# One layer of a hybrid decoder on one core: four places where the order of work on VectorE, ScalarE and GpSimd is changed

### What is the reference?

```python
h = rmsnorm(x)                                   # one projection feeds three branches and the gates
h_ml = mlstm_chunkwise(q, k, v, i, f, C, n, m)   # 4 heads of 128, matrix memory
y_rw = rwkv7_branch(...)                         # 8 heads of 64, delta rule
y_xa = memory_attention(q, mem_k, mem_v)         # 4 heads into 256 memory tokens; samples have their own
x = x + (sigmoid(gates) * (branches @ w_branch)).sum(branch) @ w_out        # "the merge"
# PEER: two sets of 128 keys, 16384 experts, 8 heads, 16 experts of each head
eidx, gate = product_key_top16(rmsnorm(x) @ w_q, k1, k2)
act = gelu(u_tab[eidx] . x);  x = x + sum(gate * act * v_tab[eidx])
y = rmsnorm(x)
```

### What was edited?

1. In the first pass the 96 gate units are spread over 76 slots, not 82, and so end six slots earlier; the ranks are spread in two slots, and later steps of a tile's choice move one slot back. SyncE issues the first loads of the second pass before it waits for the gates' stores, and not after.
2. In the mLSTM the weighted keys of the next head are made ahead of its exponents, both ahead of the state's addition; one turned tile moves from behind the normalised output to between the two copies of the numerators.
3. The barrier before the merge goes. The sample values are copied by ScalarE after the first splits of the merge; the order of the buffers in the arena is changed so that nothing that is written then is still read. GpSimd starts the tiles of phase "G" when the sample probabilities are masked, and four of these tiles are turned between the splits.
4. At the merge's end TensorE sums the last two squared rows itself, where VectorE added them before.

```diff
     if t == "x":
-        return PART1[t] + (0, 0, 1, 1, 2, 4, 4, 4)[part]
-    return PART1[t] + (0, 0, 1, 2, 3, 5, 6, 7)[part]
-def spread_slot(t):
-    return part_slot(t, 4) + 1
+        return PART1[t] + (0, 0, 1, 1, 2, 4, 4, 5)[part]
+    return PART1[t] + (0, 0, 1, 2, 3, 6, 7, 8)[part]
+def spread_slot(t, i):
+    return part_slot(t, 4) + 1 + (i if t != "x" else 0)
+def exp_slot(t):
+    return spread_slot(t, 1) + 1
 def hots_slot(u):
-    return 36 + u * 82 // (8 * NEB)
+    return 36 + u * 76 // (8 * NEB)
...
+        GWH, GWL = [sb(n, [P, 2, DT, P], F32R, part) for n in ("GWH", "GWL")]
         SGB = sb("SGB", [P, 3, T], stack=part)
...
-        DH, DL, YH, YL = [sb(n, [P, DT, T], F32R, part) for n in ("DH", "DL", "YH", "YL")]
-        GWH, GWL = [sb(n, [P, 2, DT, P], F32R, part) for n in ("GWH", "GWL")]
+        YH, YL, DH, DL = [sb(n, [P, DT, T], F32R, part) for n in ("YH", "YL", "DH", "DL")]
...
-        PA, XM, PM, PAT, KB, VBM, at_a = carve(
+        PA, XM, PM, PAT, VBM, KB, at_a = carve(
...
@@ SyncE
-            for i in range(2):
-                sp.wait_ge(S(f"gw{i}"), 16 * GPARTS * ((NEB + 1 - i) // 2))
             for e in range(3):
                 load_raw(NK + e)
                 load_act(e)
                 if e == 0:
+                    for i in range(2):
+                        sp.wait_ge(S(f"gw{i}"), 16 * GPARTS * ((NEB + 1 - i) // 2))
                     load_gates(0, 0)
@@ GpSimd
             pool.wait_ge(S("out"), 144)
+            pool.wait_ge(S("masked"), MH + 1)
+            turn_tiles("G")
             barrier(pool, 2)
-            turn_tiles("G")
-            barrier(pool, 3)
@@ ScalarE
-            for h in range(MH):
-                ps = take(act, f"do{h}")
-                out_of(f"do{h}", BR[:, 8 + h, TP:T], ps[:, 0, 0:TS], ACT.Copy)
-            barrier(act, 2)
...
             weight_high(0)
+            act.wait_ge(S("out"), 144)
             for k in range(DT):
                 nc.scalar.activation(DH[:, k, :], HT[:, k, :], ACT.Copy).then_inc(S("dhi"), 1)
             branch_weight_high(0)
-            for k in range(4):
+            for k in range(8):
                 branch_high(k)
+            for h in range(MH):
+                ps = take(act, f"do{h}")
+                out_of(f"do{h}", BR[:, 8 + h, TP:T], ps[:, 0, 0:TS], ACT.Copy)
             for i in range(3 * DT):
                 weight_high(i + 1)
-                if i == 0:
-                    for k in range(4, 8):
-                        branch_high(k)
...
@@ TensorE
-            barrier(pe, 2)
...
+                        if n == 0:
+                            pe.wait_ge(ev[SLOT[f"do{MH - 1}"]], TURN[f"do{MH - 1}"] + 1)
                         project(f"gb{n}_{j}", lambda k: BR[:, 4 * j + k, :], 4)
...
-            over_rows(room("ms2"), HT[:, 0, :]).then_inc(mm, 1)
-            barrier(pe, 3)
+            ps = room("ms2")
+            over_rows(ps, HT[:, 0, :], True, False)
+            for n in (DT - 2, DT - 1):
+                pe.wait_ge(S("sq"), 7 + n)
+                ins = over_rows(ps, HT[:, n, :], False, n == DT - 1)
+            ins.then_inc(mm, 1)
+            barrier(pe, 2)
@@ VectorE, mLSTM
             values_by_sequence(0)
             exponents(0)
+            weighted_keys(0)
...
                 give(dve, dve.tensor_copy(NU[:, 0:4, :], ...), f"n{h}")
+                turn_tile("M")
                 ps = take(dve, f"m{h}")
...
                 tt(HH, HH, bc(s3, 2, P), sem=S("hnorm"))
-                turn_tile("M")
                 dve.wait_ge(S("kvt"), h + 1)
+                if h + 1 < MH:
+                    values_by_sequence(h + 1)
+                    weighted_keys(h + 1)
+                    exponents(h + 1)
                 cn = CN[:, h].rearrange("p a b -> p (a b)")
                 tt(cn, cn, KVT, ALU.add, S("cnew"))
-                if h + 1 < MH:
-                    values_by_sequence(h + 1)
-                    exponents(h + 1)
@@ VectorE, merge
-            barrier(dve, 2)
...
-                n, places = TILES["G"][1] - DT, 6 * DT
+                n, places = TILES["G"][1] - DT - 4, 6 * DT - 2
...
-            for k in range(4):
+            for k in range(8):
                 branch_rest(k)
+                if k % 2:
+                    turn_tile("G")
             for i in range(3 * DT):
                 weight_rest(i + 1)
-                if i == 0:
-                    for k in range(4, 8):
-                        branch_rest(k)
...
-            for n in (DT - 2, DT - 1):
-                dve.wait_ge(S("sq"), 6 + n + 1)
-                add_square(HT[:, 0, :], HT[:, n, :], n == DT - 1)
-            barrier(dve, 3)
+            barrier(dve, 2)
...
             def place_hots(t):
...
-                dve.wait_ge(S("eqx"), SEQ.index(t) + 1)
+                dve.wait_ge(S("eqx"), 2 * SEQ.index(t) + 2)
```

More of the change, by code:

```diff
@@ L556, in _ @@
                     sp.dma_start(W[:, i % NW, 0:nk, 0:wd], src).then_inc(wl[i % NW], 16)
-            sp.wait_ge(bar, 12)
+            sp.wait_ge(bar, 8)
             def load_raw(s):
@@ L1133, in _ @@
                 f(HT[:, n, :], XT[:, n, :], ACT.Square, S("sq"))
-            barrier(act, 3)
+            barrier(act, 2)
             table_for_root(HT[:, DT - 1, 0:1])
@@ L1199, in exp_gates, with spread_ranks @@
                 f(GAT[:, b, 0:heads], GAT[:, b, 0:heads], ACT.Exp, S("gxe"))
-            def spread_ranks(t):
+            def spread_ranks(t, i):
                 b, n = SEQ.index(t) % 2, NX if t == "x" else P
                 act.wait_ge(S("rank"), SEQ.index(t) + 1)
[L1205 to L1208, removed]
+                nc.scalar.activation(EQ[:, i * n * PK:(i + 1) * n * PK].rearrange("p (n a) -> p n a", a=PK),
+                                     bc(ABX[:, b, i, 0:n], 2, PK), ACT.Copy).then_inc(S("eqx"), 1)
             def picked(g):
@@ L1249, in _ @@
                 for t in SEQ:
-                    if s == spread_slot(t):
-                        spread_ranks(t)
+                    for i in range(2):
+                        if s == spread_slot(t, i):
+                            spread_ranks(t, i)
+                    if s == exp_slot(t):
                         exp_gates(t)
@@ L2139, in exponents, with weighted_keys @@
                 ts(DS[0:TS], mb[0:TS, TP:T], GTM[0:TS, 4, 0, h:h + 1], ALU.subtract, 0.0, ALU.max, S("dd"))
+            def weighted_keys(h):
                 ps = take(dve, f"kt{h}")
@@ L2562, in merge_tile @@
             def merge_tile(j):
-                n, places = TILES["G"][1] - DT, 6 * DT
-                if (j + 1) * n // places > j * n // places:
+                n, places = TILES["G"][1] - DT - 4, 6 * DT - 2
+                assert n <= places
+                if j < places and (j + 1) * n // places > j * n // places:
                     turn_tile("G")
@@ L2600, in _ @@
                     dve.wait_ge(S("sq"), 6 + n)
-                    add_square(HT[:, 0, :], HT[:, n - 1, :])
+                    add_square(HT[:, 0, :], HT[:, n - 1, :], n == DT - 2)
             turn_tile("G")
```

### What did one profiled run look like?

One profiled execution on the slowest core, in us unless ns is written; L12 is line 12 of the kernel. 1 busy time (PEld: TensorE's weight loads), 2 busy tenths in 40 slices (PEclk: granted clock), 3 DMA queues, 4 the chain that ended last, 5 costly groups with the idle time before them and its releaser, 6 DMA issues.

```text
span 2340.1 us, 39798 instructions
## 1 busy us (share of the span) xinstructions
PE 2189.3 (94%) x15510; PEld 2014.7 (86%) x15510; DVE 1737.0 (74%) x3102; ACT 926.2 (40%) x1585; POOL 882.0 (38%) x1063
## 2 busy tenths in 40 slices
PE   6998987998889999899999999999997999999997
PEld 4666777985589998788988899999997999999996
DVE  4657686545745555578799898888876798899988
ACT  3333342211232222221344677777762333333332
POOL 4311310112105555255321054444443366566651
PEclk9998998999979999899999999999999999999999
DMA  5543741115619999578676499999999999999994
GB/s 169 163 136 90 259 115 34 62 48 160 243 49 295 304 304 301 176 246 276 213 240 201 144 345 372 374 355 355 375 359 370 372 388 395 400 400 395 405 402 163
DMA packets 306618, 611.54 MB, mean 261 GB/s; under 512 B 29344, under 2 KB 194224, under 8 KB 305408
## 3 DMA queue, kind: packets, MB, share of 16 engines
q0 software_dynamic: 89968, 315.00, 37.6%
q1 hardware_dynamic: 198032, 268.83, 33.7%
q10 hardware_dynamic: 18432, 25.17, 2.9%
HBM read 484.45 MB, written 124.45 MB: 260 GB/s over the span
## 4 chain that ended last, share of the span: by engine, by line
PE 53%; DVE 25%; DMA 13%; issue 4%; ACT 3%; POOL 2%; SPq 0%; DVEq 0%; ACTq 0%; POOLq 0%
PE PS L1284 53%; DMA RAW<-in_vT 6%; DMA u_rows<-arena 5%; DVE ACC L2841 4%; DVE LO L2641 4%; DVE arena L1986 4%; POOL u_rows L645 2%; DVE WL L2675 1%; DVE arena L2026 1%; DVE AIN L2670 1%; ACT HI L1147 1%; DMA gate_table<-GST 1%; DVE arena L1995 1%; DVE arena L2253 1%; DVE arena L1992 1%
## 5 line engine op out<-in xcount | busy, mean ns | idle before, releaser
L1147 ACT ACTIVATE HI<-RAW 128x1024 fp32r<-128x1024 f32 x256 | 271.3, 1060 | 401.2 <-PE PS L1284 206.1
L2641 DVE TENSOR_TENSOR LO<-RAW,HI 128x1024 fp32r<-128x1024 f32 x256 | 312.8, 1223 | 134.2 <-ACT HI L1147 133.3
L789 POOL DMA_INDIRECT GU<-u_rows,EIDX x160 | 226.6, 1416 | 408.2 <-DVE ACTG L2821 312.5
L1284 PE MATMUL PS<-HT,W 128*128 128x272 f32 (+1 forms) x1504 | 357.9, 398 | 16.6 <-DVE HT L2033 10.9
L1284 PE MATMUL PS<-XH,HI 128*128 128x384 f32 x1024 | 351.6, 343 | 15.8 <-DVE LO L2641 8.4
L1284 PEld LDWEIGHTS PS<-HT,W 128*128 128x128 f32 (+1 forms) x1504 | 283.2, 190 | 85.6 <-issue 25.3
L1284 PE MATMUL PS<-WH,HI 128*128 128x384 f32 x1024 | 343.6, 336 | 14.1 <-DVE WL L2675 12.1
L797 POOL DMA_INDIRECT GROW<-in_vT,EIDX x160 | 277.6, 1735 | 203.5 <-DVE ACC L2841 149.3
L1284 PE MATMUL PS<-XL,HI 128*128 128x384 f32 x1024 | 343.8, 336 | 0.0
L1284 PE MATMUL PS<-XH,LO 128*128 128x384 f32 x1024 | 343.6, 336 | 0.0
L1284 PE MATMUL PS<-WH,LO 128*128 128x384 f32 x1024 | 342.7, 335 | 0.0
(11 more groups left out here) (289 smaller groups left out, 3693.7 us busy)
## 6 DMA issues: line engine op xcount, KB each, us to landing
RAW<-in_uT SPq DMA_DIRECT2D x128, 512.0 KB, 6.5
RAW<-in_vT SPq DMA_DIRECT2D x128, 512.0 KB, 8.2
arena<-in_uT POOLq DMA_DIRECT2D x78, 512.0 KB, 5.4
W<-in_w_in SPq DMA_DIRECT2D x58, 512.0 KB, 5.5
u_rows<-arena POOLq DMA_DIRECT2D x216, 128.0 KB, 4.1
table_a<-AX ACTq DMA_DIRECT2D x128, 192.0 KB, 5.5
gate_table<-GST SPq DMA_DIRECT2D x48, 512.0 KB, 10.8
AIN<-table_a SPq DMA_DIRECT2D x128, 192.0 KB, 9.5
```

The source lines that it names most:

```text
L789: pool.indirect_dma_start(out=GU[n % NGU][0:P], out_offset=None, in_=flat_u, in_offset=bass.IndirectOffsetOnAxis(ap=at, axis=0)).then_inc( ...
L1147: nc.scalar.activation(HI[:, s % NRING], RAW[:, s % NRING], ACT.Copy).then_inc(S("hi"), 1)
L1284: return nc.tensor.matmul(out, lhsT, rhs, start=first, stop=last)
L2641: dve.tensor_tensor(LO_[:, s % NRING], RAW[:, s % NRING], HI[:, s % NRING].bitcast(F32), ALU.subtract).then_inc(S("lo"), 1)
```

### How fast was the old version?

| | us |
|---|---|
| median of 3 runs | 2346.05 (2345.08 to 2349.17) |
| the profiled execution | 2342.2, span 2340.1 |

### What did the forecast say?

TensorE is busy for 94% of the span, so the change pays only where TensorE waits. The terms -12 - 3.6 - 3 - 1 + 5, about -15 us, gave 2331 us, between 2322 and 2340.

### Faster or slower?

New time over old: 0.9872, so faster.

The changed kernel took 2315.6 us in the median of 4 runs (2308.98 to 2322.47), the kernel before 2345.57 us (2341.9 to 2349.17). The ratio is 0.9872 with a 95% interval of 0.9849 to 0.9895: 30 us faster, where 15 were forecast and 2322 was the lower bound. Timed again beside the same kernel before, it was 0.9892 (0.9860 to 0.9923), 25 us. The profiled execution took 2316.62 us.

What follows compares the result with a forecast made beforehand.

Steps and rivals of the forecast that it cites:

- The turn of the passes: Between first and second pass: gate stores land within the first pass, the 11.0 us TensorE stall goes; 12 us off.
- The load that was to hide behind the last slots: Turn of the passes: the load behind the gates' stores, 8.44 us, hides behind the first pass's last slots.
- A slot: First pass: some 3.4 us a slot (448 us for 128 slots), so units ending six slots earlier gain about 20 us.
- The start of the merge: Merge start: TensorE's 3.6 us wait for the splits goes, ScalarE and VectorE being idle while sample values are multiplied.
- Inside the merge: In the merge: TensorE waits 5.9 us for weight splits; with four tiles ahead, 3 us of these go.
- The end of the merge: Merge end: the merge's last addition gives 1 us.
- The mLSTM: mLSTM heads: chain loses 1.2 us a head, but tile waits cost some 2 us net in each of three; 5 us lost.
- the moved tile: mLSTM: VectorE waits till 174.5 for a copy made before at 172.5, because the previous tile's buffers are single.
- My landing time of 3.7 us: mLSTM: estimated landing of about 3.7 us for the load and stores issued from 168.5 to 171.2 us.

### Why the prediction had the direction right and the size wrong

The measured gain is waits of TensorE that went, and it has two main causes. With the changes to the passes alone (gate units six slots earlier, ranks spread over two slots, SyncE's first loads ahead of its wait for the stores) the kernel became 11.0 us faster; with the merge's changes alone (no barrier, splits beside the sample values, four early tiles, last squares on TensorE) 11.3 us; with the mLSTM's order alone 1.4 us. That is 23.7 us; the whole was measured at 30 us in four runs and at 25 in six more. The prediction said 15, too little by about 9 us against the parts' sum. Of these, 6.4 are the mLSTM, forecast as 5 us lost and measured as 1.4 gained, and 3.7 are the merge, forecast as 7.6 us gained and measured as 11.3; the passes were put 1 us too high.

**The turn of the passes: right in size, 12 forecast, 11.0 measured, by a different sum and so in part by luck.** The step was: the stores of the gates end within the first pass, so TensorE's stand of 11.0 us goes. It went; between the last matmul of the first pass and the first of the second lay 11.7 us before and 1.7 after. Two terms were missing and nearly cancel. The first pass itself became about 5 us shorter, 638 in place of 643 us in the mean. In its profiles TensorE no longer waits for ScalarE's `AX` (5.8 to 7.4 us in four profiles without these edits, none in four with them) and waits longer for VectorE's `LO` (6.0 to 8.8 us before, 11.0 to 12.5 now); that is 2 to 3 us of the 5 us, and the rest was not traced. And the second pass became about 4 us longer, 544.6 in place of 540.4 us: VectorE waits for a load of `AIN` of 13.33 us, at a DMA share of 1.03, TensorE waits 4.6 us for `AX` where it waited 1.9, and behind that pause its granted clock is 0.84 for 10 us. The load that was to hide behind the last slots did hide; another, behind it, then ended last. Whether the full DMA or the new order of the loads makes it late was not tried.

A slot was mis-read too. The prediction took 3.4 us a slot from a pass of 448 us that begins at 1320, and so 20 us for six slots. The first matmul of the pass stands at 1122.9 us, and 642.3 us over 128 slots are 5.0 us a slot. The last store was issued 15.5 us earlier against the pass's end (34.8 us ahead of it in place of 19.3), and that was enough.

**The start of the merge: right, 3.6 forecast, 3.9 in the profiles.** From the start of the memory attention to the merge's first matmul it is 84.8, 84.8 and 84.7 us in three profiles without the change and 80.8 or 80.9 in each of five with it.

**Inside the merge: mis-sized, 3 forecast, 6.2 in the profiles.** The step counted half of the 5.9 us of waits for weight splits as gone. Nearly all of them went (1.7 us are left), and it is the early tiles that did it: with every other change of the merge but with all tiles at their old places the gates took 226.7 us, as before (227.2), and with four tiles ahead 221.1. These four turns cost nothing where they now stand (80.8 us up to the merge's first matmul with them, 80.9 without), since TensorE multiplies the sample values there and VectorE had been idle (in the kernel before it was busy for 0.00 of the 10 us from 660 to 670). End to end the two kernels differ by 4.5 us; the profiles, with the stretch below, would have 11. The sign is the same, but the profiled execution without the early tiles was the slowest of 12, and the size stays between the two.

**The end of the merge: mis-sized, 1 forecast, 4.4 in the profiles, and 1.3 behind it.** From the last gate to the end of the norm it is 71.6 us in the mean without the change and 67.1 with it. With every merge change but the early tiles it is 73.2, no shorter than before, so this gain too is seen only with the tiles: a VectorE with fewer tiles in hand also feeds the output projection in time (without the early tiles TensorE waited 2.6 us for `GWL` and 2.4 for `YL` behind the gates, with them 1.0 and nothing). The step that gave 1 us was the last squares on TensorE. Its wait of 2.4 us for VectorE's addition did go, also without the early tiles, but it was never tried alone.

**The mLSTM: wrong in sign, 5 us lost forecast, 1.4 us gained measured.** The step that failed was: the moved tile has to wait for the stores of the tile before, 3 us in each of three heads. Over the whole mLSTM VectorE waited 1.1, 1.8 and 1.7 us for them in the three profiles of the new order. My landing time of 3.7 us was near enough (where VectorE had to wait, the wait ended 2.9 to 4.7 us behind the issue of the last store), but I set it against the moment at which the numerators came in one head, the second, where VectorE waited 2.0 us for them. In the third head of the same profile it waited 6.1 us, and in the second head of the other profiles of the old order 5.6 to 6.1. In the changed kernel's profile TensorE delivered them 5.4 us after VectorE was ready for them, and so the stores had landed.

What goes with the difference is the granted clock. In the kernel before, the profile shows 0.98 of full speed from 167 to 187 us. In the profile of a kernel with the same instructions in the mLSTM the stretch has 0.73: TensorE was busy for 2.06 of the 5 us up to 165, and then the clock was at the lower of its two levels (0.50, 1.2 in place of 2.4 GHz); in the kernel before TensorE was busy for 3.03 us of that stretch and had 0.94 behind it. In the third head of the kernel before the clock was 0.50 too, from 190 to 195 us. Over the 120 us from 127 to 247 it was 0.90 in the quick profile and 0.83 in the other. The mLSTM took 112.4 us in the profile that the prediction read, and 119.6, 122.0, 122.1 and 122.5 in four others of the same order. So its rows showed the quickest case, and with them the tile's landing looked critical. That the clock is the cause is read from profiles; no run set it.

The Trainium skill ("TensorE: Matmul & The Clock Gate", Part 1, on the clock gate) says that the monitor behind the clock runs free of the kernel's start, so that the number of slow matmuls differs from run to run of the same kernel. The five profiles of the old order fit that: the same order of work differs by up to 10 us, which is 0.4% of this kernel.

**What stays open.** The 30 us of the first comparison are 6 above the sum of the parts. The second comparison of the whole (25 us, interval 18 to 33) and the scatter of the kernel before (2330.61 to 2353.6 us in 35 runs) leave room for chance as the whole reason; a help that the parts give each other was not seen, nor excluded. For the merge the stretches of the profiles give 15.8 us and the end-to-end comparison 11.3, between 7.0 and 15.5; what makes up the difference is not known. The stretch between the mLSTM and the memory attention, which no part touches, took 353.4 to 360.9 us in eight profiles. That the new order in the mLSTM is faster at all rests on profiles (115.4, 115.5 and 118.0 against a median of 122.0 us) and on two comparisons by time, one with an interval that includes zero and one in which the intervals of the two kernels overlap. Of the two edits in it, the keys and the tile, neither was tried alone, and neither were the earlier gate units, the ranks over two slots and SyncE's order in the passes.

### What carries over to other kernels?

Price a stretch in which the clock changes level from more than one profile, or give its terms a bound on either side: here one profile stood 7 to 10 us below four others of the same code. Work that an engine does for later stages is cheapest where TensorE runs something that this engine doesn't feed: with four tile turns moved there nearly all waits for weight splits in the merge went, and the benefit reached into the stage after it. Read a wait in every repetition of a loop, not in one: the second head had 2.0 us where the third, in the same profile, had 6.1. When a transfer leaves the critical path on a full DMA, look for the next transfer behind it: of about 16 us won ahead of the second pass 4 came back that way.

### What did the runs show of the hardware?

The scatter of one program on one chip was 1%: 35 runs of the kernel before went from 2330.61 to 2353.6 us. In the profiles most stretches repeat within 1 to 2 us (84.8, 84.8, 84.7 ahead of the merge), the second pass within 4. The mLSTM, where TensorE stops for 2 to 3 us in each head, differs by 10 us with the same instructions, and the stretch behind it by 7.5.
